# A hybrid GLA and ConvFFN layer on eight cores: feed-forward half with six of nine convolution taps on VectorE

**Profiler page.** The page is one execution under the profiler, slowest core; times in us unless marked ns, Lnnn a source line. Parts: engine busy times, 40 slices in busy tenths (PEclk is TensorE's granted clock), DMA queues, the critical chain, the costliest instruction groups (busy, mean ns, idle before and its releaser), DMA issues.

```text
span 1363.4 us, 18901 instructions; the slowest of 8 cores (1338.8 to 1363.4 us)
## 1 busy us (share of the span) xinstructions
PE 1064.8 (78%) x5497; PEld 495.3 (36%) x5497; DVE 609.8 (45%) x1074; ACT 540.2 (40%) x1093; POOL 130.2 (10%) x156
## 2 busy tenths in 40 slices
PE   0296978868895759985768985539999999958996
PEld 0132433323443424434333433314444444423442
DVE  1132333412426713355712446547778777840322
ACT  1153432442326373325563334515555555530121
POOL 4000000011000001100001010040000000011332
PEclk9997888969997769996879997869999999988998
DMA  9938666299868388986479963493432241029223
GB/s 169 170 75 184 144 146 161 102 195 140 124 93 160 119 170 110 139 123 149 133 150 141 124 101 85 132 210 39 53 40 31 35 53 23 1 70 192 93 93 139
DMA packets 139880, 157.21 MB, mean 115 GB/s; under 512 B 34109, under 2 KB 113267, under 8 KB 139524
## 3 DMA queue, kind: packets, MB, share of 16 engines
q0 software_dynamic: 85200, 83.47, 43.1%
q1 hardware_dynamic: 54580, 72.54, 17.3%
HBM read 205.37 MB, written 34.08 MB: 176 GB/s over the span
## 4 chain that ended last, share of the span: by engine, by line
PE 63%; DMA 20%; ACT 6%; issue 4%; DVE 4%; another core or an unknown queue 1%; POOL 1%; DVEq 0%; SPq 0%; POOLq 0%; ACTq 0%
PE ps L703 18%; PE ps L1028 8%; PE ps L1003 8%; DMA wab<-w_ada 8%; PE ps L1080 7%; DMA wb<-w_in 5%; PE ps L1023 5%; PE ps L561 3%; DMA xn2T_s<-xn_1 2%; PE ps L929 2%; DMA xn<-xn2T_s 2%; DMA wdr<-w_down 1%; PE ps L557 1%; PE psm L565 1%
## 5 line engine op out<-in xcount | busy, mean ns | idle before, releaser
L703 PE MATMUL ps<-xg,wb 128*128 128x512 bf16 x1344 | 315.7, 390 | 39.0 <-DMA wb<-w_in 22.9
L703 PEld LDWEIGHTS ps<-xg,wb 128*128 128x128 bf16 x1344 | 131.4, 100 | 206.5 <-issue 68.5
L1003 PE MATMUL ps<-xn,wu 128*128 128x512 bf16 x528 | 174.8, 385 | 28.2 <-DMA xn<-xn2T_s 28.2
L1028 PE MATMUL ps<-xn,wg 128*128 128x512 bf16 x528 | 181.8, 379 | 0.0
L1080 PE MATMUL ps<-wdr,hT 128*128 128x512 bf16 x462 | 114.2, 388 | 20.6 <-DMA wdr<-w_down 20.6
L1045 DVE SCALAR_TENSOR_TENSOR accp<-hA,cwA,accp 128x512 f32<-128x512 bf16 x132 | 98.0, 747 | 8.4 <-ACT accp L1038 3.8
L1023 PE MATMUL ps<-hA,dg 128*128 128x512 bf16 x264 | 98.3, 380 | 0.6 <-DVE hA L1010 0.5
L1003 PEld LDWEIGHTS ps<-xn,wu 128*128 128x128 bf16 x528 | 52.0, 99 | 93.8 <-issue 33.5
L1080 PEld LDWEIGHTS ps<-wdr,hT 128*128 128x128 bf16 x462 | 45.9, 100 | 78.3 <-issue 26.4
L1028 PEld LDWEIGHTS ps<-xn,wg 128*128 128x128 bf16 x528 | 51.6, 98 | 62.1
L689 POOL DMA_DIRECT2D wb<-w_in x42 | 36.7, 875 | 381.6 <-PE ps L703 181.7
(11 more groups left out here) (258 smaller groups left out, 1636.9 us busy)
## 6 DMA issues: line engine op xcount, KB each, us to landing
wb<-w_in POOLq DMA_DIRECT2D x42, 1024.0 KB, 11.7
wab<-w_ada POOLq DMA_DIRECT2D x6, 2048.0 KB, 18.5
p1xt<-xin SPq DMA_DIRECT2D x12, 512.0 KB, 12.4
wb<-w_out POOLq DMA_DIRECT2D x6, 1024.0 KB, 10.6
x1r<-x_s SPq DMA_DIRECT2D x12, 512.0 KB, 5.5
y<-x1r SPq DMA_DIRECT2D x12, 512.0 KB, 2.7
wu<-w_up POOLq DMA_DIRECT2D x11, 512.0 KB, 5.7
wg<-w_gate POOLq DMA_DIRECT2D x11, 512.0 KB, 5.7
```

The source lines that it names most:

```text
L703: A("pe", lambda E, k=k, b=b: E.matmul(PS[b][:], lhsT=wt[:, k, j * 128:(j + 1) * 128], rhs=rhs[:, k, :], start=(k == 0), stop=(k == 7)), r ...
L1003: A("pe", lambda E, b=b, k=k, t0=t0, i=i, j=j: E.matmul(PS[b][:], lhsT=wu[i][:, k, j * 128:(j + 1) * 128], rhs=xn[:, k, t0:t0 + 512], star ...
L1028: A("pe", lambda E, bg=bg, k=k, t0=t0, i=i, j=j: E.matmul(PS[bg][:], lhsT=wg[i][:, k, j * 128:(j + 1) * 128], rhs=xn[:, k, t0:t0 + 512], s ...
```

**Timings so far.**

| what | before |
|---|---|
| time, median of 3 runs | 1374.62 us (lowest 1369.6) |
| profiled execution: span of its slowest core | 1363.4 us (its own device time is not listed apart) |
| TensorE busy | 1064.8 us, 78% |
| VectorE busy | 609.8 us, 45% |
| ScalarE busy | 540.2 us, 40% |
| GpSimd busy | 130.2 us, 10% |
| chain that ended last | TensorE 63%, DMA 20%, ScalarE 6%, issue 4%, VectorE 4% |

**Task.**

```python
def dwconv3x3(x, w, b, rows, width):      # depthwise, zero padded, on a (rows, width) grid
    ...
def block(...):
    ...
    x = x + ga1 * mix                      # token mixing: GLA and short convolution
    xn2 = rmsnorm(x, norm2_g) * (1.0 + sc2) + sh2
    hup = dwconv3x3(xn2 @ ffn_w_up, ffn_conv_w, ffn_conv_b, rows, width)
    y = (jax.nn.silu(hup) * (xn2 @ ffn_w_gate)) @ ffn_w_down
    x = x + ga2 * y
...
y_prompt = rmsnorm(xp, normf_g)            # context: grid of 1 row, 256 wide
y_sample = rmsnorm(xs, normf_g)            # latent: grid of 16 rows, 64 wide
```

**Change tried.**

- The masked copies, the mask inputs and their loads are gone. The up projection is copied once, by ScalarE, and a tap is a view of rows of 63 instead of 64 (255 instead of 256) elements.
- TensorE does the three taps of the middle row for all tokens, 9 matmuls a chunk instead of 15. VectorE does the other six taps of the first 1024 tokens: one in two pieces of 512, which also takes the result out of PSUM, and five over 1024. Two small VectorE operations put back the row crossings of the cores whose sequences are 256 wide, with a weight that is zero on the others.
- The diagonals are made by one VectorE operation a chunk; SiLU and the product with the gate go over 1024 and 1536 tokens.
- Up and gate weights come as one transfer for two chunks from an array laid out in that order; the down weights have space of their own and are loaded during up, one transfer for two chunks. There is no barrier between up and down, and the first two down tiles run their first 20 chunks ahead of the last two.
- In the down half the residual add is on VectorE by halves, the square too on ScalarE, the inverse root on GpSimd; output is stored by halves.
- The scheduler takes PSUM banks itself in this half; its cost table, its hand-over cost and its number of DMA semaphores a queue change for the whole kernel, and waits on one semaphore are merged.

```diff
-DEF_COST = {"pe": 0.235, "act": 0.62, "dve": 0.62, "pool": 1.4}
+DEF_COST = {"pe": 0.22, "act": 0.62, "dve": 0.70, "pool": 1.3}
...
-                x = d.fin + (0.45 if d.eng != op.eng else 0.1)
+                x = d.fin + (0.35 if d.eng != op.eng else 0.05)
...
-ND = 6
+    def __init__(self, nc, es, dummies=None, nd=12):
...
+            for e_, tp_ in ((0, 3), (1, 5)):
+                A("dve", lambda E, e_=e_, tp_=tp_: E.tensor_scalar(out=cwE[:, e_, :], in0=cwT[:, tp_ * NFC:(tp_ + 1) * NFC], scalar1=lnk_t[:, 1:2], scalar2=-1.0, op0=ALU.mult, op1=ALU.mult),
...
-            for i in range(2):
-                A("sp", lambda E, i=i: E.dma_start(out=mkf[:], in_=msk[i].partition_broadcast(128)), writes=["mkf"], dma=True)
...
-                    A("dve", ... E.tensor_tensor(out=buf[:, 0, o0:o0 + 512], in0=PS[b][:], in1=mk[:, 0, t0:t0 + 512], op=ALU.mult)
-                    A("dve", ... E.tensor_tensor(out=buf[:, 2, o0:o0 + 512], in0=PS[b][:], in1=mk[:, 1, t0:t0 + 512], op=ALU.mult)
...
-            S.barrier()
...
+    def load_ug(cb):
+        i = cb % 3
+        A("pool", lambda E, i=i, cb=cb: E.dma_start(out=wu[i][:], in_=w_ug[cb]), writes=[(wu[i],)], dma=True, cost=7.0, after=[first])
+    def load_dn(cb):
+        A("pool", lambda E, cb=cb: E.dma_start(out=wdr[cb][:], in_=w_dn[cb]), writes=[(wdr[cb],)], dma=True, cost=7.0, after=[lastcopy[0]])
...
+    for c in range(NFC):
...
+        if c % 2 == 0 and c // 2 + 2 < NFC // 2:
+            load_ug(c // 2 + 2)
+        if c % 2 == 1:
+            load_dn(c // 2)
+        A("dve", ... E.tensor_tensor(out=dgc[:], in0=identb[:].unsqueeze(1).to_broadcast([128, 3, 128]), in1=cwv[:, 3:6, c:c + 1].to_broadcast([128, 3, 128]), op=ALU.mult)
+        for gi in range(3):
+            (8 up matmuls of 512, then)
+            A("act", ... E.copy(out=ha[:, 64 + gi * 512:576 + gi * 512], in_=v[:])      # gi < 2, else hb
+        for gi in range(3):
+                E.matmul(v[:], lhsT=dgc[:, 1, :], rhs=src, start=True, stop=False)
+                E.matmul(o2[:, :, 1:wd], lhsT=dgc[:, 0, :], rhs=s2[:, :, 0:wd - 1], start=False, stop=False)
+                return E.matmul(o2[:, :, 0:wd - 1], lhsT=dgc[:, 2, :], rhs=s2[:, :, 1:wd], start=False, stop=True)
+        for gi in range(3):
+            (8 gate matmuls of 512, then)
+            A("act", ... E.copy(out=gs[:, t0:t0 + 512], in_=v[:])
+        for gi in range(2):
+            A("dve", ... E.scalar_tensor_tensor(out=ac[:, gi * 512:gi * 512 + 512], in0=ha[:, gi * 512:gi * 512 + 512], scalar=col, in1=v[:], op0=ALU.mult, op1=ALU.add)
+        for (dr, dw) in [(1, 0), (-1, -1), (-1, 1), (1, -1), (1, 1)]:
+            src = ha[:, 64 + 64 * dr:64 + 64 * dr + 1024].rearrange("p (r w) -> p r w", w=64)
+            (rows of 63 where dw is not 0)
+            A("dve", ... E.scalar_tensor_tensor(out=dst, in0=src, scalar=col, in1=dst, op0=ALU.mult, op1=ALU.add), cost=1.28)
+        for (e, src, dst) in [(0, hv[:, :, 0:3, 63], av[:, :, 1:4, 0]), (1, hv[:, :, 1:4, 0], av[:, :, 0:3, 63])]:
+            A("dve", ... E.scalar_tensor_tensor(out=dst, in0=src, scalar=cwE[:, e, c:c + 1], in1=dst, op0=ALU.mult, op1=ALU.add), cost=0.12)
+        A("act", ... E.activation(out=s_[:, 1024:1536], in_=v[:], func=AF.Silu, bias=bias)
+        A("act", ... E.activation(out=s_[:, 0:1024], in_=ac[:], func=AF.Silu, bias=bias)
+        A("dve", ... E.tensor_tensor(out=hT[c][:], in0=gs[:], in1=s_[:], op=ALU.mult), cost=1.8)
...
+    SPLIT = NFC - 2
+    for t in range(NT):
...
+        if t < 2:
+            for hf in range(2):
+                seg(vs[hf], t, hf, 0, SPLIT)
+            for hf in range(2):
+                seg(vs[hf], t, hf, SPLIT, NFC)
...
-                        A("pool", ... E.tensor_tensor(out=x1t[p][:, hsl], in0=x1t[p][:, hsl], in1=yb[:, ti, hsl], op=ALU.add)
+            A("dve", ... E.tensor_tensor(out=xr[:, hsl], in0=xr[:, hsl], in1=yt[:, hsl], op=ALU.add)
+            A("act", ... E.activation(out=yt[:, hsl], in_=xr[:, hsl], func=AF.Square, accum_out=st[:, p, hf:hf + 1])
```

More of the change, by code:

```diff
@@ L21 @@
 class Op:
[L22 removed]
+    __slots__ = ("eng", "fn", "deps", "odeps", "needs_inc", "dma", "dsem", "dval", "ms", "seq", "phase", "cost", "lat", "fin", "tag", "tab", "allocs", "pvs", "prio")
     def __init__(self, eng, fn, dma):
@@ L34, in __init__, with __getitem__ @@
         self.fin = 0.0
-PRIO_W = 0.035
[L37 to L43, removed]
-DEF_COST = {"pe": 0.235, "act": 0.62, "dve": 0.62, "pool": 1.4}
+        self.tab = None
+        self.allocs = ()
+        self.pvs = ()
+        self.prio = 0.0
+class PV:
+    def __init__(self, S):
+        self.S = S
+        self.users = []
+        self.left = 0
+        self.bank = None
+    def __getitem__(self, idx):
+        return self.S.banks[self.bank][idx]
+class Buf:
+    def __init__(self, S, nc, name, shape, dt, off):
+        self.h = nc.alloc_sbuf_tensor_at(name, shape, dt, offset=off)
+        size = 4 if dt == F32 else 2
+        for s in shape[1:]:
+            size *= s
+        self.a, self.b = off, off + size
+        self.name = name
+        self.ops = []
+        self.marks = set()
+        self.dead = False
+        self.older = [o for o in S.bufs if o.a < self.b and self.a < o.b]
+        S.bufs.append(self)
+    def __getitem__(self, idx):
+        return self.h[idx]
+PRIO_W = 0.035
+FBASE = 28704
+DEF_COST = {"pe": 0.22, "act": 0.62, "dve": 0.70, "pool": 1.3}
+TABLE_COST = 1.3
 class Sched:
-    def __init__(self, nc, es, dummies=None):
+    def __init__(self, nc, es, dummies=None, nd=12):
         self.nc = nc
+        self.nd = nd
         self.engs = {"pe": nc.tensor, "act": nc.scalar, "dve": nc.vector,
@@ L51, in __init__ @@
         self.sem = {e: es.enter_context(nc.semaphore("s_" + e)) for e in self.engs}
-        self.dsems = {q: [es.enter_context(nc.semaphore("d_%s%d" % (q, i))) for i in range(ND)]
+        self.dsems = {q: [es.enter_context(nc.semaphore("d_%s%d" % (q, i))) for i in range(nd)]
                       for q in ("sp", "pool")}
@@ L58, in __init__, with pv, buf, _root @@
         self.dummies = dummies
-        self.reorder = True
         self.prio_w = PRIO_W
-    def add(self, eng, fn, reads=(), writes=(), dma=False, cost=None):
+        self.banks = []
+        self.bufs = []
+        self.tag = ""
+    def pv(self):
+        return PV(self)
+    def buf(self, name, shape, dt, off):
+        return Buf(self, self.nc, name, shape, dt, off)
+    @staticmethod
+    def _root(t):
+        return t[0] if isinstance(t, tuple) else t
+    def add(self, eng, fn, reads=(), writes=(), dma=False, cost=None, tab=None, after=(), lat=None, prio=0.0):
         op = Op(eng, fn, dma)
+        op.tab = tab
+        op.prio = prio
         deps = {}
+        pvs = []
         for t in reads:
@@ L68, in add @@
                 deps[id(w)] = w
-            if isinstance(t, str) and t.startswith("ps"):
+            r0 = self._root(t)
+            if isinstance(r0, PV):
+                pvs.append(r0)
+            if isinstance(r0, PV) or (isinstance(t, str) and t.startswith("ps")):
                 for r in self.readers.get(t, ()):
@@ L72, in add @@
                         deps[id(r)] = r
+            if isinstance(r0, Buf):
+                assert not r0.dead, r0.name
+                r0.ops.append(op)
         for t in writes:
@@ L78, in add @@
                 deps[id(r)] = r
+            r0 = self._root(t)
+            if isinstance(r0, PV):
+                pvs.append(r0)
+            if isinstance(r0, Buf):
+                assert not r0.dead, r0.name
+                if t not in r0.marks:
+                    r0.marks.add(t)
+                    for o in r0.older:
+                        o.dead = True
+                        for x in o.ops:
+                            deps[id(x)] = x
+                r0.ops.append(op)
+        for x in after:
+            if x is not None:
+                deps[id(x)] = x
+        seen = set()
+        for v in pvs:
+            if id(v) in seen:
+                continue
+            seen.add(id(v))
+            if not v.users:
+                op.allocs = tuple(op.allocs) + (v,)
+            v.users.append(op)
+        op.pvs = tuple({id(v): v for v in pvs}.values())
         ph = len(self.phases) - 1
@@ L81, in add @@
         for d in deps.values():
-            if d.phase != ph:
+            if d.phase != ph or d is op:
                 continue
             op.odeps.append(d)
-            if d.eng == "pe" and eng == "pe" and not d.dma and not dma:
+            if d.eng == "pe" and eng == "pe":
                 continue
@@ L93, in add @@
         op.seq = self.nseq
-        op.tag = getattr(self, "tag", "")
+        op.tag = self.tag
         self.nseq += 1
@@ L100, in add @@
             op.cost = cost if cost is not None else DEF_COST[eng]
-            op.lat = op.cost
+            op.lat = op.cost if lat is None else lat
         self.phases[-1].append(op)
@@ L112, in _schedule @@
         order = {e: [] for e in self.engs}
```

(136 more changed lines are left out.)

290 lines of the change are left out of this document (129 added, 161 removed).

**Forecast.** The prediction took TensorE to bound the up half, before and after. Its terms, 28 + 24 + 5 + 2 - 4 = 55 us saved, gave 1320 us, with a range of 1295 to 1346 us.

**Outcome.** New time over old: 0.9446, so faster.

| what | before | after |
|---|---|---|
| time, median of 5 runs | 1369.6 us | 1294.1 us |
| ratio, with its 95% interval | | 0.9446 (0.9423 to 0.9469) |
| profiled execution: its time, span of its slowest core | span 1363.4 us | 1293.67 us, span 1292.1 us |
| span, mean of the eight cores | 1351.7 us | 1281.9 us |

The change is faster by 75.5 us in the medians and by 69.8 us in the mean span. (The medians hold one slow execution of each kernel, 1508.39 and 1423.54 us, in the second of which four cores show a lower granted clock; such executions are left out of the ratio and of all that follows.)

The account below looks back on a forecast made before the run.

Parts of the forecast that it names:

- The mixing half at 0 us: Token-mixing half: new scheduler costs reorder it in either direction; nothing entered the sum, only the range was widened.
- 132 matmuls less in up, 28 us: Up half of the feed-forward part: 132 matmuls go over 22 chunks, 28 us less if TensorE stays the limit.
- VectorE stays below TensorE, 10.7 against 12.2 us a chunk: Up half: VectorE needs 10.7 us a chunk against TensorE's 12.2, 87% busy, so TensorE should stay the limit.
- 4 us for waits on VectorE: Up half: TensorE sometimes waits for the busier VectorE, so 4 us are taken off the gain.
- 5 us at the start: Start of the feed-forward half: without masks and with long contiguous rows, the first transfers give back 5 of 25.89 us.
- The gap between up and down, 24 us: Start of down: weights loaded during up and the split of the first two tiles remove the wait, 24 us less.
- 20.18 us of transfer: Start of down: the chain before shows 20.18 us for the down weights behind the barrier, a wait expected to go.
- 3.6 us for a low clock: Start of down: 109 matmuls at granted clock 0.78 took some 3.6 us more than at full clock.
- 2 us at the tail: End of the kernel: the tail loses the GpSimd adds, perhaps 2 us less.

**Why the prediction was too cautious.**

The forecast was 1320 us with a range from 1295 to 1346 us; the kernel takes 1294.1 us. The main cause of the measured gain is the feed-forward half, 473.5 to 420.2 us in the mean of the cores: fewer matmuls in up, and down weights that are there when down begins. A second, unforeseen part of 16.5 us came in the token-mixing half (878.2 to 861.7 us), from the scheduler.

The forecast took 55 us off the feed-forward half and nothing off the rest. By stretches, in us, means of the eight cores:

| stretch | before | after | difference | forecast |
|---|---|---|---|---|
| token-mixing half | 878.2 | 861.7 | -16.5 | 0 |
| from there to the last matmul of up | 323.9 | 297.6 | -26.3 | -28 - 5 + 4 = -29 |
| from there to the last matmul of down | 137.0 | 114.0 | -23.0 | -24 |
| from there to the end | 12.6 | 8.7 | -3.9 | -2 |

The total of the feed-forward half, 55 against 53.3 us, came out better than its parts: 2.7 us too much in the first of its stretches, 1 us in the second, 1.9 us too little at the tail.

- **The mixing half at 0 us, "in either direction": this is the step that failed.** The forecast took the new scheduler settings as a matter of order alone, with no sign, and put nothing into the sum; 16.5 us were measured. With all old scheduler settings put back in the mixing half alone, that half ended at 878.7 us, where the kernel before had 878.2 and the changed one 861.7 us. By stage it is two things. In the backward pass, merged waits bring 11 to 13 us (with the order old in both, 270.7 us with single waits, 258.1 and 259.8 us with merged ones), of which the new order gives back some 2 us (261.6 us). In the forward pass the new order brings about 8 us (608.4 to 600.0 us). The profiled execution of the changed kernel was the best of four in this: in three variants whose mixing half is the same, that half ended at 863.1, 863.2 and 867.4 us, so that 14 to 15 us are nearer to what the settings bring. The backward pass was no longer with six DMA semaphores a queue (258.1 us) than with twelve (259.8 us). The diff showed the merging of the waits, and the trace before showed a load issued 5.0 us after the start of the ScalarE operations that it waits for (151.00 to 156.01 us), where the same load with merged waits needs 1.1 us; the prediction read neither as a term.
- **132 matmuls less in up, 28 us: right.** With the three taps of the upper row put back on TensorE, the feed-forward half took 448.5 us instead of 420.2 us, 28.3 us more. TensorE set the time of a chunk before and after.
- **VectorE stays below TensorE, 10.7 against 12.2 us a chunk: right.** It measured 10.6 us by its operations' means. The 1536-wide product, estimated from steps of the rows at 1.76 us, took 1.754 us. The Trainium skill, in "VectorE: DVE Perf Modes", section on the TRN2 errata, gives (N + 151) / 0.96 ns for a float32 add of two tensors; for 1536 elements that would be 1757 ns, an estimate, and this trace's product of two float32 tensors, at 1754 ns, agrees.
- **4 us for waits on VectorE: near the number by luck.** On the slowest core up took 273.3 us from first to last matmul, where 22 x 57 matmuls at 0.2146 us would be 269.1 us. But TensorE had no idle time in it. The first 24 matmuls, behind 32 us without work and at a granted clock that began at 0.50, took 7.77 us, where 24 took 5.18 us later; that is 2.6 of the 4.2 us. The rest lies in the rate of 0.2146 us, which counts matmuls that reach over a window's edges: 16 matmuls in a row took 3.45 us, 0.216 us each.
- **5 us at the start: not realized.** The wait for tokens in the chain shrank from 25.89 to 24.44 us only. TensorE runs without waiting for tokens from 24.9 us after the start of their load, and before from 26.0 us; but before, 14 matmuls ran while it waited, and now none does. In both kernels 3 MB of weights and 3 MB of tokens come at this point, before also the masks; why the first tokens land later now was not tested.
- **The gap between up and down, 24 us: right in cause and near in size.** Down matmuls now follow the last tap at once, and the stretch to the last down matmul is 23.0 us shorter. With the loads of the down weights moved to the end of up (issued about 20 us before its last matmul) the half was 21.0 us longer; with the barrier alone put back, 5.3 us. So it was mainly the loading. The forecast's own sum, 20.18 us of transfer and 3.6 us for a low clock, was less sound than its total. It left out the 5 us from the last gate matmul to the issue of the load (1212.4 to 1217.42 us) and did not see that twelve down matmuls ran within the transfer, at 4.74 us instead of 2.6 us, so that some 2 of its 3.6 us were counted twice.
- **2 us at the tail: 3.9 us were measured.**
- **The base.** Before was taken at 1374.62 us, the median of three runs; over five it is 1369.6 us. That is 5 of the 26 us between forecast and result.

What in the new order shortens the forward pass was not settled: no experiment divides the costs from the hand-over times, and no single wait that accounts for the 8 us was found.

**What to carry to other kernels.**

When a diff touches the code that orders and emits all instructions, the untouched stages are part of the change: compare each stage's end in both traces before explaining the sum. A wait that has long been fulfilled is not free: where a reload depends on every one of 64 readers, wait for the last alone. Where TensorE runs without gaps, count its matmuls and move work to an engine that has room; here 10.6 us of VectorE beside 12.2 us of TensorE a chunk still cost nothing; and load what the next stage needs while the present one leaves the DMA idle.

**What the runs showed of the hardware.**

- A wait instruction whose value had long been reached cost GpSimd 61 to 67 ns: 63 of them delayed a load by 3.8 to 4.2 us (5.32 against 1.13 us from the same ScalarE operations to the load). The Trainium skill, in "Advanced Engine Details and Errata", section Network/Comms, gives 50 to 100 ns for a sequencer's reading of a semaphore value; the measured 61 to 67 ns lie within it.
- VectorE's taps over row views of 63 out of 64 elements ran at the pace of plain ones: 1265 ns for 1008 elements, 1282 ns for 1024. A repair of 12 elements took 238 ns; by the step to 1008 elements, about 1.03 ns each, some 225 ns of it are fixed cost, an estimate.
- Down weights in flight during up cost TensorE nothing that shows: 234 matmuls in a window of 50 us with these transfers (64 GB/s in all), 233 without them (43 GB/s).
- With down right behind up, TensorE never stopped and its granted clock stayed at 1.00 (2.4 GHz). In the kernel before, TensorE ended its last gate matmul at 1212.4 us and idled until 1230.00 us; the clock read 0.50 (1.2 GHz) from 1217 to 1232 us. Twelve matmuls from 1230.00 us took 4.74 us, 0.395 us each. After another wait of 3.0 us the first 2.3 us of matmuls ran at 0.50, the next 2.5 us read 0.82, and from 1242.5 us on it was 1.00 again.
